# Expert weights of a mixture of experts: the second expert's loads move from SyncE's queue to GpSimd's

## What was changed

The loop body that issues the loads becomes a function with an engine and an expert as arguments. SyncE runs it for the first expert of each pair; GpSimd, after its parameter loads, runs the same loops for the second. Slots, semaphores, values waited for and sources are as they were. Six loads of a pair are now issued by each engine.

```diff
+        def load_experts(eng, it, j, expert):
+
+            for n, (kind, xx, q) in enumerate(PAIR_SLOTS):
+                if xx == expert:
+                    src = w["exp_w1_2" if kind == "w1" else "exp_w2_2"][2 * j + xx, q]
+                    eng.wait_ge(expert_slot_free, 12 * it + (n + 1))
+
+                    eng.sem_inc(expert_load_claimed, 1)
+                    eng.dma_start(expert_place(n), src).then_inc(expert_loaded[n % PAIR_RING], 16)
+
...
-            def pair(it, j):
-                for n, (kind, xx, q) in enumerate(PAIR_SLOTS):
-                    src = w["exp_w1_2" if kind == "w1" else "exp_w2_2"][2 * j + xx, q]
-                    sp.wait_ge(expert_slot_free, 12 * it + (n + 1))
-
-                    sp.sem_inc(expert_load_claimed, 1)
-                    sp.dma_start(expert_place(n), src).then_inc(expert_loaded[n % PAIR_RING], 16)
-
-            over_pairs(sp, pair)
+            over_pairs(sp, lambda it, j: load_experts(sp, it, j, 0))
...
                 pool.dma_start(dst, src).then_inc(late_loaded, 16)
+
+            over_pairs(pool, lambda it, j: load_experts(pool, it, j, 1))
```

## What the kernel has to compute

```
logits = xf @ router_w + router_b
top_val, top_idx = lax.top_k(logits, 4)
gate = jax.nn.softmax(top_val, axis=-1)
...
def expert_block(args):
    tok, e = args
    hcat = xf[tok] @ w1[e] + b1[e]              # w1[e]: 1024 x 2048
    h_glu = jnp.minimum(hcat[:, :D_FF_2], SWIGLU_LIMIT)
    h_lin = jnp.clip(hcat[:, D_FF_2:], -SWIGLU_LIMIT, SWIGLU_LIMIT)
    act = h_glu * jax.nn.sigmoid(SWIGLU_ALPHA * h_glu) * (h_lin + 1)
    return act @ w2[e] + b2[e]                  # w2[e]: 1024 x 1024
...
y = jax.ops.segment_sum(y_buf.reshape(n_buf, d) * buf_w[:, None], buf_tok, num_segments=n_tok)
```

## Where the time went without the edit

| What | Value |
|---|---|
| median of three runs | 2272.9 us |
| the profiled execution's own time | 2271.05 us |
| span in its trace | 2269.3 us |
| PE busy | 2104.4 us (93%) |
| DVE, ACT, GpSimd busy | 856.6, 655.3, 11.6 us |
| bytes moved | 589.63 MB, mean 260 GB/s |
| moved by SyncE's queue (q1, hardware) | 580.13 MB, 53120 packets |
| moved by GpSimd's queue (q0, software) | 5.00 MB, 1456 packets |
| expert matmuls, line 2210 | 692.4 us busy, 63.1 us idle before them, ended by expert loads |
| granted clock of TensorE | 0.97 of full speed |

### One profiled run, no edit

One profiled execution on the slowest core, in us unless ns is written; L12 is line 12 of the kernel. 1 busy time (PEld: TensorE's weight loads), 2 busy tenths in 40 slices (PEclk: granted clock), 3 DMA queues, 4 the chain that ended last, 5 costly groups with the idle time before them and its releaser, 6 DMA issues.

```text
span 2269.3 us, 28446 instructions
## 1 busy us (share of the span) xinstructions
PE 2104.4 (93%) x11148; PEld 1360.8 (60%) x11148; DVE 856.6 (38%) x1498; ACT 655.3 (29%) x1012; POOL 11.6 (1%) x23
## 2 busy tenths in 40 slices
PE   7889999889997999899989999999999999999997
PEld 7849997849995876767679533333333333333332
DVE  5757776666764225653631211111111111111112
ACT  4435555435555223233441101111111111111111
POOL 0000000000000000000000000000000000000000
PEclk9999999999998899999999989999999999999999
DMA  7325544335546354002124669999999999999996
GB/s 279 112 93 199 186 167 150 141 114 203 186 167 237 130 223 176 27 23 90 75 93 160 267 253 410 428 428 429 429 422 429 429 428 421 426 417 428 428 427 263
DMA packets 55823, 589.63 MB, mean 260 GB/s; under 512 B 6640, under 2 KB 7328, under 8 KB 10000
## 3 DMA queue, kind: packets, MB, share of 16 engines
q1 hardware_dynamic: 53120, 580.13, 63.0%
q0 software_dynamic: 1456, 5.00, 0.8%
q10 hardware_dynamic: 1152, 3.20, 0.4%
HBM read 587.26 MB, written 1.05 MB: 259 GB/s over the span
## 4 chain that ended last, share of the span: by engine, by line
PE 73%; DMA 14%; DVE 6%; issue 3%; ACT 2%; SPq 0%; ACTq 0%; DVEq 0%
PE psum L1822 45%; PE psum L2210 20%; DMA slots<-exp_w_dram 13%; PE psum L2200 3%; PE psum L2225 2%; PE psum L2310 2%; DMA work<-ret_norm_g_dram 1%; DVE split_weights L1401 1%; DVE work L1527 0%; DMA slots<-ffn_up_dram 0%; DVE split_rows L1208 0%; DVE split_weights L1230 0%; SPq L799 0%; PE psum L1842 0%; DVE work L1619 0%
## 5 line engine op out<-in xcount | busy, mean ns | idle before, releaser
L2210 PE MATMUL psum<-slots,work 128*64 128x512 f32 x3072 | 692.4, 606 | 63.1 <-DMA slots<-exp_w_dram 63.1
L2210 PEld LDWEIGHTS psum<-slots,work 128*64 128x64 f32 x3072 | 228.1, 139 | 503.6 <-issue 503.6
L1822 PE MATMUL psum<-split_rows,split_weights 128*128 128x256 f32 (+1 forms) x3744 | 494.7, 294 | 24.9 <-DVE split_weights L1230 8.9
L1822 PEld LDWEIGHTS psum<-split_rows,split_weights 128*128 128x128 f32 x3744 | 476.0, 194 | 44.9 <-issue 14.2
L1230 DVE TENSOR_TENSOR split_weights<-slots,split_weights 128x1024 fp32r<-128x1024 f32 x180 | 218.9, 1223 | 155.9 <-ACT split_weights L896 155.1
L896 ACT ACTIVATE split_weights<-slots 128x1024 fp32r<-128x1024 f32 x180 | 189.9, 1058 | 221.5 <-PE psum L1822 184.7
L1822 PE MATMUL psum<-split_weights,split_rows 128*128 128x512 f32 (+1 forms) x1104 | 247.7, 383 | 0.0
L1822 PEld LDWEIGHTS psum<-split_weights,split_rows 128*128 128x128 f32 x1104 | 203.9, 194 | 41.6 <-issue 2.7
L871 ACT ACTIVATE work<-psum 128x512 f32<-128x512 f32 (+4 forms) x179 | 94.8, 537 | 441.9 <-PE psum L2210 292.4
L1822 PE MATMUL psum<-work 128*128 128x128 f32 (+7 forms) x984 | 178.4, 340 | 29.4 <-issue 8.3
L1822 PEld LDWEIGHTS psum<-work 128*128 128x128 f32 (+1 forms) x984 | 140.2, 201 | 68.7 <-issue 48.8
(11 more groups left out here) (242 smaller groups left out, 1330.9 us busy)
## 6 DMA issues: line engine op xcount, KB each, us to landing
slots<-exp_w_dram SPq DMA_DIRECT2D x192, 2048.0 KB, 16.3
slots<-w_in_dram SPq DMA_DIRECT2D x56, 1024.0 KB, 4.9
slots<-ffn_up_dram SPq DMA_DIRECT2D x44, 1024.0 KB, 4.8
slots<-ada_w_dram SPq DMA_DIRECT2D x24, 1024.0 KB, 7.0
slots<-ffn_down_dram SPq DMA_DIRECT2D x20, 1024.0 KB, 4.8
slots<-w_out_dram SPq DMA_DIRECT2D x12, 1024.0 KB, 5.0
slots<-w_branch_a_dram SPq DMA_DIRECT2D x4, 1024.0 KB, 8.8
slots<-w_branch_b_dram SPq DMA_DIRECT2D x4, 1024.0 KB, 5.2
```

What stands on the lines that cost most here:

```text
L1822: return nc.tensor.matmul(out_, lhsT, rhs, start=first, stop=last)
L2210: return nc.tensor.matmul(b[rows, :], lhs[:, rows], rhs, start=first, stop=last, skip_group_check=True)
```

## Measured

The edit cost 0.74% of the run time.

The changed kernel took 2288.53 us (median of 6 runs, 2281.16 to 2298.27) against 2272.68 us before (median of 6 runs); the ratio is 1.0074, 95% interval [1.0054, 1.0095]. That is 15.8 us slower. The profiled execution took 2285.63 us, its span is 2284.0 us.

The account below looks back on a forecast made before the run. The expert stage was taken as bound almost equally by busy DMA engines and a PE-load loop. Bandwidth unchanged, GpSimd's later start adds 0.7 us per pair, times 16, 11 us: predicted 2284 us, range 2266 to 2316.

Parts of the forecast that it names:

- The direction and the size: Whole kernel: slower, by an estimated 11 us; chances slower 0.53, same 0.33, faster 0.14.
- the sum: Expert stage: an estimated 0.7 us per pair, times 16 pairs, gives 11 us, with no slack in the loop.
- The bandwidth term: Expert-stage loads: bytes, slots and order of waits stay, so the DMA time at 427 GB/s does not move.
- Only one thin spot per pair: Expert stage: DMA engines always busy except 376 GB/s from 1380 to 1400 us, from slots not yet free.
- A side figure: Period from one 18 us DMA piece to the next: 58.7 us, twelve loads, 25.2 MB at 428 GB/s.
- What is added is GpSimd's slower start: After each thin spot GpSimd's load starts later than SyncE's: less than 4.3 us, about 1; estimated cost 0.7 per pair.
- SyncE has the next load queued already: After the thin spot GpSimd's stream stays behind by about SyncE's lead; the second expert's last w2 load lands later by it.
- PE needs both experts: At each quarter PE waits for both experts' loads, so an earlier landing of the first expert's gains nothing.
- The way to the other side: Two queues overlap packet gaps, stage from 427 to about 433 GB/s, 13 us saved, 2260 us; chance of faster 0.14.

## Review

### Why the prediction was right, and which of its steps were not

**What set the time.** The expert stage works in a loop: PE frees ring slots, loads refill them, and PE can't finish a pair until its last two w2 loads are there. The change made the later of these two land 1.2 us later (34.6 us after the issue of the pair's seventh load, 33.4 before), and a pair took 59.93 instead of 59.16 us. The main cause is that the second queue lags behind the first. The restart is the one point of each pair where the queues have little or nothing left and get their next loads, the seventh (SyncE's) and the eighth (GpSimd's) of the pair's twelve. There SyncE's load moved its first packet 1.0 us after its issue. GpSimd's, issued 0.5 us after SyncE's, moved its first packet 4.1 us after its own issue, 3.6 us after SyncE's, and the two last w2 loads still landed 3.2 us apart. So in the end SyncE's queue took half of the bandwidth for loads that PE needed later. That the lag is enough was shown with it made by hand: with the second expert on ScalarE's hardware queue the kernel took 2272.55 us, as before; with one of that queue's loads per pair issued 3.6 us after SyncE's instead of 0.1 us it took 2289.94 us, ratio 1.0087 [1.0056, 1.0117].

**Where the time is lost.** The 16 KB packets in the traces can be counted for each load (means of pairs 2 to 15). From the issue of the seventh load to the last w2 packet the kernel before moved 817 packets in 31.6 us and the changed kernel 818 in 32.3 us. In the changed kernel 35 of them belong to the next pair, before none; in return only 15 instead of 49 were left of the loads before the seventh to keep the engines busy at the restart. So the engines began 99 packets in the first 5 us, against 120 before; from then on the rate was the same (26.3 and 26.2 packets per us). The 21 packets that are missing at the restart are 0.8 us, the loss of a period. What is lost is engine time at the restart, and what empties the queues there is the share given to later loads before it. The other 0.5 us of the 1.2 lies between the start of the last packet and the landing (2.3 us against 1.8).

**The direction and the size** came out as forecast: 11 us slower was said, 15.8 us measured. Some 10.7 us of it lie in the 14 full periods that can be compared, 0.77 us for each; the estimate was 0.7. The other 4 us in the profiled spans lie before and in the first pair, which the sum did not have; half of that precedes the first expert matmul and wasn't traced to a cause. That 0.7 came so near is in part luck: it was a lead put at about 1 us whose cost was taken nearly whole, and the lead was 3.6 us, of which about a fifth was lost.

**The bandwidth term does not move, since one queue already fills the engines.** Right in that the second queue found nothing to fill: the stretch from 1700 to 2000 us went from 427 to 421 GB/s, not up. The Trainium skill says the same (DMA: Bandwidth & Descriptors, Issuing engines are not separate DMA queues): loads issued by several engines run on the same 16 DMA engines and save only the issue time. The trace agrees. The missing 6 GB/s are missing at the restarts: in the 5 us from the one in the fourth pair the engines moved 288 GB/s, where the kernel before moved 426.

**"Only one thin spot per pair, 376 GB/s in the stretch from 1380 to 1400 us."** A thin spot is a stretch in which the loads don't fill the engines. The one stretch was taken for every pair, and it is the second pair's. In ten of pairs 2 to 15 of the kernel before the sixth load landed some 4.2 us after the seventh was issued, and the engines stayed full over the restart. A thin spot in every pair came only with the change. A side figure was off too: a period was put at 58.7 us, and it was 59.16; the sum does not use it.

**"What is added is GpSimd's slower start", an estimate of about 1 us.** This is the step that failed, in two ways. GpSimd isn't slow to start when its queue works alone: with all twelve loads on it the kernel took 2270.3 us, ratio 0.9996 [0.9985, 1.0007], and a load issued into a nearly empty queue landed after 7.9 us, where SyncE's fastest took 7.7. The prediction had read slowness from small parameter loads and from one 1 MB load of 9.2 us, which ran beside other traffic. The Trainium skill gives about 1 us to the first byte for a GpSimd load and about 0.6 us for a SyncE load (DMA: Bandwidth & Descriptors, Latency and other measured facts); with a queue to itself, GpSimd's first packets came after 1.2 us and SyncE's after 1.0 us, near that. And the lead was mis-sized: it was 3.6 us. Part of it comes with any second queue: in the same place ScalarE's load moved its first packet 1.4 us after SyncE's, and that kernel lost nothing. A load that finds its own queue empty while another queue runs at full rate moved its first packet late on every engine: 3.7 us after its issue on GpSimd (with the restart's loads all on SyncE), 3.0 on ScalarE (in the kernel with the lag by hand), 3.4 on SyncE (in a kernel in which it issues its w2 loads late). That a lead of 3.6 us costs only 0.77 us per pair is because a lead doesn't cost its full length: the engines work meanwhile, on loads that are needed too.

**SyncE has the next load queued already, so GpSimd's stream stays behind, and the load PE waits for lands later.** Right, and the runs show it: the further the two last landings lay apart in the kernels with two queues (1.1, 1.5, 2.4, 3.2, 3.8, 7.5 us), the slower the kernel (ratios 1.0000, 1.0004, 1.0046, 1.0074, 1.0087, 1.0157; the first two don't differ from 1). With the two loads of ring slot 1, one of them GpSimd's restart load, back on SyncE the loss was gone (2272.4 us), though that also lightened GpSimd's queue to four loads of twelve.

**PE needs both experts, so that the first expert's load lands earlier buys nothing.** Only half right. With the roles of the two queues swapped, GpSimd for the first expert and SyncE for the second, the kernel took 2280.53 us, 8 us less than the change and 8 more than before. GpSimd's loads still landed last, but by less.

**The way to the other side**, that two queues overlap the gaps between packets and bring 433 GB/s, did not happen: no kernel with two queues was faster than the kernel before.

**What stays open.** Why a load issued into an empty queue waits 3 to 4 us while another queue is at work, and why GpSimd's waits 4.1 us at the restart where ScalarE's waits 2.7. Why the lag is smaller with the roles swapped. The packet counts come from one profiled execution of each kernel. An attempt to hold SyncE back until GpSimd's load had landed made SyncE's queue the late one (2307.07 us), so no run shows the software queue beside SyncE's without any lag. For the kernel with ScalarE's queue, the one profiled execution had a period of 59.55 us, 0.4 longer than before, though the times don't differ; a loss under about 0.15% isn't excluded there.

### What to carry to other kernels

Where a consumer needs loads in a fixed order and the transfer engines are already full, a second queue had nothing to gain here, and one queue gives each load the whole bandwidth in the order of need. If loads are split over two queues, watch the point where the queues run empty, and see from issue-to-landing times of each queue whether they restart together; last landings 3 to 4 us apart, in a period of 59, cost 0.7 to 0.9%. A queue's slowness is read neither from small loads nor from loads beside other traffic: compare it alone, and then in its place beside the other queue.

### What the runs showed of the hardware that was not expected

- GpSimd's 2 MB loads move at nearly the rate of SyncE's: 423 GB/s from 1700 to 2000 us with all loads on its queue, 427 in the kernel before, and the median time was that of the kernel before.
- A load issued into an empty queue while another queue runs at full rate moved its first packet 3 to 4 us after its issue, whichever engine issued it: GpSimd 3.7 us, SyncE 3.4 us, ScalarE 3.0 us. With little or no other traffic SyncE's came after 1.0 us, GpSimd's after 1.2 us.
- At the restart of the changed kernel GpSimd's load had no packet moved from 1510.4 to 1514.0 us, with its issue at 1509.99 us, though SyncE's queue had been empty too until then.
- The first packets after an empty spell are slow: 337 GB/s in that stretch, at an engine share of 100.3%. The 16 KB packets begun between 0.9 and 1.9 us after the issue of the seventh load took 1.2 us each in the mean of pairs 2 to 15, against 0.6 us in steady flow.
